# Residual sums, the second pair's weight sums and low parts on GpSimd around the first layer norm

### What does this kernel compute?

```python
mix = (g[:, :, 0] * (o_sw @ lw['w_up_sw'])
       + g[:, :, 1] * (o_h @ lw['w_up_hg'])
       + g[:, :, 2] * (o_m @ lw['w_up_mx']))
h = layer_norm(ALPHA * x + mix @ lw['w_o'], lw['ln1_w'], lw['ln1_b'])
ff_gate, ff_up = jnp.split(h @ lw['w_ffn_in'], 2, axis=-1)
y = layer_norm(ALPHA * h + (jax.nn.silu(ff_gate) * ff_up) @ lw['w_ffn_out'], lw['ln2_w'], lw['ln2_b'])
```

### Which lines change?

The sum of x's high and low part is formed on GpSimd during the last branch, so that an evacuation of "o" is one VectorE step. The second pair's (q = 1) four weight sums and four low parts, and the low parts of the third and fourth input sums, are formed on GpSimd. One part of the first half's norm stands one tile later in the schedule, so that a weight split comes ahead of it, and the steps between the norm and the first pairs are re-ordered.

```diff
-                  if q or what not in ("pair_hi", "combine", "pair_lo")]
+                  if q > 1 or what not in ("pair_hi", "combine", "pair_lo")]
...
                     if kind[:4] == "gate" and cc == 0:
                         steps += [("branch", br, j) for j in range(4)]
+                        if br == 2:
+                            steps += [("residual", cc) for cc in range(KT)]
...
     extras = {(KT - 3, 1): [("parts", 1, 0)], (KT - 4, 1): [("var", 1, 0), ("norm", 1, 0, 0)],
-              (KT - 5, 1): [("norm", 1, 0, 1)]}
+              (KT - 6, 1): [("norm", 1, 0, 1)]}
...
+    steps += [("second_combine", x) for x in ("S1", "S3", "S2", "S4")]
     late.append(out(first[2], late="all"))
-    steps.append(("x_sums", 0))
+    steps += [("x_sums", 0), ("pair_hi", "S1", 0)]
     out(first[3])
     steps += late[0]
-    steps += [("x_sums", 1), ("pair_hi", "S1", 0)]
+    steps += [("pair_hi", "A0", 1), ("second_lo", "A0"), ("x_sums", 1)]
     out(first[4])
     steps += late[1]
-    steps += [("x_sums", 2), ("pair_hi", "S24", 0)]
+    steps += [("pair_hi", "S24", 0), ("pair_hi", "S1", 1), ("second_lo", "S1")]
     out(first[5])
-    steps += [("pair_lo", "S1", 0), ("pair_lo", "A0", 0), ("pair_lo", "S24", 0), ("pair_hi", "A1", 0)]
-    for key in ffn_order(1):
-        out(key)
-    steps += [("x_sums", 3), ("pair_lo", "A1", 0)]
+    steps += [("x_sums", 2), ("pair_lo", "S1", 0), ("pair_lo", "A0", 0), ("pair_hi", "A1", 0),
+              ("pair_hi", "S24", 1), ("second_lo", "S24")]
+    second = ffn_order(1)
+    out(second[0])
+    steps.append(("pair_lo", "S24", 0))
+    out(second[1])
+    steps += [("x_sum_lo", 2), ("x_sums", 3), ("pair_lo", "A1", 0), ("x_sum_lo", 3), ("pair_hi", "A1", 1),
+              ("second_lo", "A1")]
...
+            def second_combine(name):
...
+                pool.tensor_tensor(out, x, y, op).then_inc(combined_second, 1)
+
+            def second_low(group):
+
+                pool.wait_ge(pair_hi, HI_NO[group, 1])
...
+                pool.tensor_tensor(out, x, f32(hi), ALU.subtract).then_inc(pair_lo_second, 1)
...
+                elif s[0] == "residual":
+                    c = s[1]
+                    if c == 0:
+                        pool.wait_ge(branch_split, 12)
+                        pool.wait_ge(state_out[0], 32)
+                        pool.wait_ge(state_out[1], 32)
+                    pool.tensor_tensor(Y[1][:, c, :], f32(XL[:, c, :]), f32(XH[:, c, :]), ALU.add)\
+                        .then_inc(residual, 1)
...
+                elif s[0] == "x_sum_lo":
+                    t = s[1]
+                    pool.wait_ge(x_sum_hi, t + 1)
+                    pool.tensor_tensor(TSL[:, t], TS[:, t], f32(TSH[:, t]), ALU.subtract).then_inc(x_sum_lo_pool, 1)
...
-                    dve.scalar_tensor_tensor(out=y, in0=f32(XL[:, idx, cols]), scalar=ALPHA, in1=bank,
-                                             op0=ALU.mult, op1=ALU.add).then_inc(bank_free[b], 1)
+                    dve.wait_ge(residual, idx + 1)
+                    dve.scalar_tensor_tensor(out=y, in0=y, scalar=ALPHA, in1=bank, op0=ALU.mult, op1=ALU.add)\
+                        .then_inc(bank_free[b], 1)
                     out_saved(dve, key)
-                    dve.scalar_tensor_tensor(out=y, in0=f32(XH[:, idx, cols]), scalar=ALPHA, in1=y,
-                                             op0=ALU.mult, op1=ALU.add).then_inc(y_ready, 1)
+                    dve.engine_nop().then_inc(y_ready, 1)
...
-                for t in {1: (0,), 3: (1, 2, 3)}.get(i, ()):
+                for t in {1: (0,), 3: (1,)}.get(i, ()):
```

More of the change, by code:

```diff
@@ L447 @@
             _no[_s[1:]] = len(_no) + 1
+SECOND_LO = [s[1] for s in SCHEDULE if s[0] == "second_lo"]
 Y_NO = {}
@@ L653, in build_decoder_layer @@
         hidden_ready, hidden_hi, hidden_split = (sem(n) for n in ("hidden_ready", "hidden_hi", "hidden_split"))
-        bias_step, x_sum, x_sum_hi, x_sum_lo = (sem(n) for n in ("bias_step", "x_sum", "x_sum_hi", "x_sum_lo"))
+        bias_step, x_sum, x_sum_hi, x_sum_lo, x_sum_lo_pool = (
+            sem(n) for n in ("bias_step", "x_sum", "x_sum_hi", "x_sum_lo", "x_sum_lo_pool"))
         gate_in, up_in = ([sem(f"{n}{i}") for i in range(k)] for n, k in (("gate_in", 2), ("up_in", 3)))
@@ L658, in build_decoder_layer @@
             sem(n) for n in ("snapped", "summed_c11", "summed_c12", "summed_c22", "pair_silu"))
-        tiles_summed = sem("tiles_summed")
+        tiles_summed, residual = sem("tiles_summed"), sem("residual")
+        combined_second, pair_lo_second = sem("combined_second"), sem("pair_lo_second")
         ln_lo = [sem(f"ln_lo{i}") for i in range(2)]
@@ L715, in product_done, with combine_done @@
             eng.wait_ge(product, PRODUCT_NO[name, q])
+        def combine_done(eng, name, q):
+            if q == 1:
+                eng.wait_ge(combined_second, {"S1": 1, "S3": 2, "S2": 3, "S4": 4}[name])
+            else:
+                eng.wait_ge(combined, COMBINE_NO[name, q])
         def saved(eng, *what):
@@ L937, in pair_product @@
                     "P6": (TSH[:, 1], TSL[:, 1]), "P7": (TSH[:, 2], TSL[:, 2]), "P4": (TSH[:, 3], TSL[:, 3])}[name]
-                sums = {"P5": 1, "P6": 2, "P7": 3, "P4": 4}.get(name)
+                sums = {"P5": (x_sum_lo, 1), "P6": (x_sum_lo, 2), "P7": (x_sum_lo_pool, 1),
+                        "P4": (x_sum_lo_pool, 2)}.get(name)
                 if q == 0 and sums:
-                    pe.wait_ge(x_sum_lo, sums)
+                    pe.wait_ge(*sums)
                 first = name in ("P1", "P5", "P2")
@@ L959, in pair_product @@
                     bank = BANK[odd]
-                pe.wait_ge(pair_lo, LO_NO[group, q])
+                if q == 1:
+                    pe.wait_ge(pair_lo_second, SECOND_LO.index(group) + 1)
+                else:
+                    pe.wait_ge(pair_lo, LO_NO[group, q])
                 for k in range(KH):
@@ L1437, in load_states @@
                 load(state_in[h % 2], SIN[h % 2][:], a["state_in"][:, h].rearrange("b d e -> d b e"))
+            def second_combine(name):
+                gate, up = A0[1], A1[1]
+                s1, s2, s4 = (SS[1][:, i] for i in range(3))
+                if name == "S1":
+                    pool.wait_ge(up_in[1], 16)
+                    out, x, y, op = s1, up[:, 0:KH, :], up[:, KH:KT, :], ALU.add
+                elif name == "S3":
+                    pool.wait_ge(gate_in[1], 16)
+                    pool.wait_ge(combined_second, 1)
+                    out, x, y, op = up[:, 0:KH, :], gate[:, 0:KH, :], up[:, 0:KH, :], ALU.subtract
+                elif name == "S2":
+                    out, x, y, op = s2, s1, gate[:, 0:KH, :], ALU.subtract
+                else:
+                    pool.wait_ge(combined_second, 3)
+                    out, x, y, op = s4, gate[:, KH:KT, :], s2, ALU.subtract
+                pool.tensor_tensor(out, x, y, op).then_inc(combined_second, 1)
+            def second_low(group):
+                pool.wait_ge(pair_hi, HI_NO[group, 1])
+                ph = PH[1]
+                if group == "A0":
+                    pool.wait_ge(combined_second, 4)
+                    out, x, hi = A0L[1][:, :, :], A0[1][:, :, :], ph[:, 0:2].rearrange("p s k n -> p (s k) n")
+                elif group == "S1":
+                    out, x, hi = SSL[1][:, 0], SS[1][:, 0], ph[:, 4]
+                elif group == "S24":
+                    out, x, hi = SSL[1][:, 1:3], SS[1][:, 1:3], ph[:, 5:7]
+                else:
+                    out, x, hi = A1L[1][:, :, :], A1[1][:, :, :], ph[:, 2:4].rearrange("p s k n -> p (s k) n")
+                pool.tensor_tensor(out, x, f32(hi), ALU.subtract).then_inc(pair_lo_second, 1)
             pool.wait_ge(pv_ready, n_att)
@@ L1490, in _ @@
                     last_sum[half] = n_sums
+                elif s[0] == "second_combine":
+                    second_combine(s[1])
+                elif s[0] == "second_lo":
+                    second_low(s[1])
+                elif s[0] == "x_sum_lo":
+                    t = s[1]
+                    pool.wait_ge(x_sum_hi, t + 1)
+                    pool.tensor_tensor(TSL[:, t], TS[:, t], f32(TSH[:, t]), ALU.subtract).then_inc(x_sum_lo_pool, 1)
                 elif s == ("hidden_hi", LATE_HI[-1]):
@@ L1698, in pair_split @@
                 elif group == "S1":
-                    act.wait_ge(combined, COMBINE_NO["S1", q])
+                    combine_done(act, "S1", q)
                     if q >= 2:
@@ L1703, in pair_split @@
                 elif group == "S24":
-                    act.wait_ge(combined, COMBINE_NO["S4", q])
+                    combine_done(act, "S4", q)
                     if q >= 2:
@@ L1708, in pair_split @@
                 else:
-                    act.wait_ge(combined, COMBINE_NO["S3", q])
+                    combine_done(act, "S3", q)
                     if q >= 2:
@@ L2021, in x_sums @@
                     ins.then_inc(x_sum, 1)
```

(4 more changed lines are left out.)

### What does the profiler show before the change?

How to read it: one execution, slowest core, us unless ns; L and a number is a source line. 1 busy time by engine, 2 the same in 40 slices (tenths; PEclk the granted TensorE clock), 3 DMA queues, 4 the chain that set the end, 5 groups by cost and what they waited for, 6 DMA issues and landing times.

```text
span 1061.2 us, 20906 instructions
## 1 busy us (share of the span) xinstructions
PE 1010.1 (95%) x8486; PEld 970.0 (91%) x8486; DVE 700.3 (66%) x1148; ACT 452.9 (43%) x872; POOL 160.4 (15%) x242
## 2 busy tenths in 40 slices
PE   6799999999999999999999989799999999999994
PEld 6799888988999998889999988799999999999993
DVE  5932466446778789756646588888887886632446
ACT  3633455443445554225222266555455455311221
POOL 2612000012065454510000120000000000000004
PEclk9999999999999999999999999999999999999998
DMA  9446221236322222442322453033233332323432
GB/s 286 98 128 233 61 59 42 60 96 198 106 74 68 61 62 60 127 124 66 94 81 80 140 151 88 21 99 100 81 111 89 87 113 75 115 74 91 137 97 90
DMA packets 167454, 106.73 MB, mean 101 GB/s; under 512 B 12072, under 2 KB 161248, under 8 KB 167344
## 3 DMA queue, kind: packets, MB, share of 16 engines
q1 hardware_dynamic: 161584, 85.01, 28.3%
q0 software_dynamic: 5120, 18.03, 5.4%
q10 hardware_dynamic: 656, 2.36, 0.6%
HBM read 99.42 MB, written 6.95 MB: 100 GB/s over the span
## 4 chain that ended last, share of the span: by engine, by line
PE 79%; DVE 12%; ACT 4%; issue 3%; DMA 1%; POOL 1%; SPq 1%; DVEq 0%; ACTq 0%; POOLq 0%
PE bank L870 13%; PE bank L871 12%; PE bank L872 12%; PE bank L963 7%; PE bank L966 7%; PE bank L965 7%; PE bank L920 3%; PE bank L918 3%; PE bank L919 3%; DMA w_raw<-in_w_mem_kv 1%; ACT w_hi L1537 1%; DVE decay_q L2191 1%; ACT probs L1586 1%; PE bank L986 1%; PE bank L1074 1%
## 5 line engine op out<-in xcount | busy, mean ns | idle before, releaser
L870 PE MATMUL bank<-x_lo,w_hi 128*128 128x288 f32 x864 | 263.2, 305 | 5.3 <-ACT w_hi L1537 3.0
L871 PE MATMUL bank<-x_hi,w_lo 128*128 128x288 f32 x864 | 254.5, 295 | 0.0
L872 PE MATMUL bank<-x_hi,w_hi 128*128 128x288 f32 x864 | 254.4, 294 | 0.0
L870 PEld LDWEIGHTS bank<-x_lo,w_hi 128*128 128x128 f32 x864 | 162.8, 188 | 14.1 <-issue 11.3
L871 PEld LDWEIGHTS bank<-x_hi,w_lo 128*128 128x128 f32 x864 | 162.4, 188 | 0.1
L872 PEld LDWEIGHTS bank<-x_hi,w_hi 128*128 128x128 f32 x864 | 162.1, 188 | 0.0
L785 DVE TENSOR_TENSOR w_lo<-w_raw,w_hi 128x1024 fp32r<-128x1024 f32 x82 | 102.3, 1251 | 63.4 <-ACT w_hi L1537 63.2
L1537 ACT ACTIVATE w_hi<-w_raw 128x1024 fp32r<-128x1024 f32 x88 | 92.5, 1054 | 62.3 <-PE bank L872 38.8
L963 PE MATMUL bank<-x_sum_lo,pair_hi 128*128 128x288 f32 x320 | 95.4, 298 | 7.0 <-DVE hidden L1973 3.5
L966 PE MATMUL bank<-x_sum_hi,pair_hi 128*128 128x288 f32 x320 | 94.9, 297 | 0.0
L785 DVE TENSOR_TENSOR w_lo_out<-w_raw_out,w_hi_out 128x1024 fp32r<-128x1024 f32 (+1 forms) x30 | 35.3, 1178 | 70.1 <-ACT w_hi_out L1537 69.8
(11 more groups left out here) (341 smaller groups left out, 2489.2 us busy)
## 6 DMA issues: line engine op xcount, KB each, us to landing
w_raw<-in_w_in SPq DMA_DIRECT2D x46, 512.0 KB, 3.9
up_weights<-in_w_ffn_in SPq DMA_DIRECT2D x20, 512.0 KB, 4.0
gate_weights<-in_w_ffn_in SPq DMA_DIRECT2D x20, 512.0 KB, 5.1
w_raw_out<-in_w_ffn_out SPq DMA_DIRECT2D x20, 512.0 KB, 4.0
w_raw<-in_w_o SPq DMA_DIRECT2D x14, 512.0 KB, 3.8
w_raw<-in_w_mem_kv SPq DMA_DIRECT2D x8, 512.0 KB, 5.9
mem_ring<-in_mem_k_s POOLq DMA_DIRECT2D x8, 512.0 KB, 4.8
mem_ring<-in_mem_v_s POOLq DMA_DIRECT2D x8, 512.0 KB, 4.3
```

Of the source, the lines that this page charges most:

```text
L870: pe.matmul(bank[:, 0:n], wh, lo, start=(i == 0), stop=False)
L871: pe.matmul(bank[:, 0:n], wl, hi, start=False, stop=False)
L872: mm = pe.matmul(bank[:, 0:n], wh, hi, start=False, stop=(i == len(parts) - 1))
```

### How fast was the old version?

| | |
|---|---|
| timed runs | 1064.91, 1065.91, 1069.04 us |
| profiled execution, its own time as span | 1061.2 us |
| PE busy | 1010.1 us (95%) |
| DVE busy | 700.3 us (66%) |
| ACT busy | 452.9 us (43%) |
| POOL busy | 160.4 us (15%) |
| mean granted TensorE clock | 0.990 |
| 618 to 640 us: PE, DVE, POOL busy | 18.58, 18.63, 5.07 us of 22 |
| 640 to 660 us: PE, DVE, POOL busy | 17.37, 16.01, 0.00 us of 20 |
| 660 to 692 us: PE, DVE, POOL busy | 26.06, 27.65, 0.00 us of 32 |

### What happened to the run time?

About level: a run takes 0.42% more time than it did.

The changed kernel took 1071.11 us (median of 7 runs, 1070.0 to 1075.39); the kernel before, run beside it, took 1066.53 us (1064.91 to 1070.3). The ratio is 1.0042, 95% interval 1.0022 to 1.0062: slower by about 4.5 us.

What follows compares the result with a forecast made beforehand. TensorE was taken as the limit around the first layer norm except for waits of 7.9 us together. Gains 1.8 + 1.5 + 0.7 + 0.6, less 1.0, rounded up to about 4.5 us, gave 1061.4 us, range 1056.5 to 1066.5.

Steps and rivals of the forecast that it cites:

- The residual sums lie in a stage that TensorE bounds and cost nothing: Third branch of the attention part: forming the residual sums on GpSimd there was claimed to cost no time.
- About 1 us was taken off for GpSimd's subtractions beside VectorE: Norm and first pairs: some 16 us of GpSimd subtractions beside VectorE's were claimed to cost about 1 us.
- The estimate of 2.8 us for a low part of 1024 columns: Low parts moved to GpSimd: about 2.8 us each, estimated from 288 columns taking 0.80 us.
- 1 to 2 us were expected before the first product: Before the first pair product: re-ordered steps let VectorE empty the bank earlier, gaining 1 to 2 us of a 3.5 us wait.
- half of a 1.4 us wait: Around the first layer norm: TensorE's 1.4 us wait for a low part of weights was to lose about half.
- The moved split and the shorter evacuations: First layer norm: split moved forward, four late evacuations each lose about 0.46 us; second half's norm starts about 1.8 us earlier.
- 1.8 + 1.5 + 0.7 + 0.6 - 1.0: Whole gain: earlier norm 1.8, first product 1.5, weights' low part 0.7, smaller waits 0.6, less 1.0 for GpSimd beside VectorE.
- The 0.9 us that round it up to 4.5: End of the sum: rounding up to about 4.5 us for what the shorter pause may spare.
- the 0.6 for smaller waits: Stretch around the first layer norm: smaller waits of TensorE were to give 0.6 us.
- The rival that was named: Last input-sum or second pair's low parts come late from GpSimd, holding VectorE up too: about 1070.5 us; slower by over 0.5%: 0.06.
- The chance of 0.06: Whole kernel: the chance given to ending slower by over 0.5%.

### Why was the prediction wrong?

The prediction was 1061.4 us, 4.5 us faster; the kernel became about 4.5 us slower. The main cause of the measured 0.42% is the work that was given to GpSimd, at two places. In the traces it stands beside VectorE steps that read two operands from SBUF, and holds them up. The low parts and sums of the second pair cost the larger share by the point estimates: with them, and ScalarE's splits for them, back where they were, the kernel took 1065.71 us, 1.0001 of before, against 1.0042 for the change. The residual sums, back to back, cost less: moved alone to GpSimd they made the kernel before 1.0025 times as long. With the sums one by one and the second pair back on VectorE the rest of the change was a gain, 0.9959 (0.9944 to 0.9975). That each of the two is a loss is shown by the times: with either one put back to that last kernel the ratio is 1.0001 (0.9979 to 1.0022, the sums back to back) or 1.0016 (0.9998 to 1.0035, the second pair on GpSimd), above its interval. Which one is larger is not certain, and which of the hold-ups makes the second pair's share is not shown: with the longest one gone, that of the fourth input sum, the kernel still took 1070.81 us.

- "The residual sums lie in a stage that TensorE bounds and cost nothing": this step failed. The prediction took a stage where TensorE is always busy for one with slack on VectorE; the slack there is per evacuation, not per stage. Eight sums on GpSimd ran for 13.1 us without a pause, a weight subtraction that came in between took 7.41 us in place of 1.23, TensorE waited 4.5 us for the evacuation behind it, and its granted clock then stood at the lower level (1.2 of 2.4 GHz; 0.83 in the mean of 20 us). The stage, the third branch of the attention part, took 80.26 us in place of 73.18. With the same sums one per gate tile it took 73.20 us.
- About 1 us was taken off for GpSimd's subtractions beside VectorE: right mechanism, size too small, about 4.4 us by the ratios with and without the second pair's work (1.0042 and 1.0001). The estimate of 2.8 us for a low part of 1024 columns was near (2.40 to 3.37 us). But only the smallest collisions cost the 0.5 us that the prediction had read in the trace of the kernel before (an input sum of four steps took 2.27 us in place of 1.80), and the second pair's four weight sums on GpSimd were left out. Beside them the first pair's four weight sums took 6.4 us in place of 2.7, so that the second half's norm began 2.0 us after its factor was there; the fourth input sum took 6.03 us in place of 1.79. The stretches around them grew by 1.9 and 4.1 us.
- 1 to 2 us were expected before the first product, and half of a 1.4 us wait. The 3.5 us pause became two of 2.5 and 1.3 us, and in place of the 1.4 us came 4.9 us for ScalarE's first snapshot (its copy of a product out of the bank), which in ScalarE's order stands behind the split of the delayed fourth input sum. With GpSimd's low parts started after that sum, the 4.9 us were gone.
- The moved split and the shorter evacuations: right in kind. The 3.0 us wait vanished and the stretch from the first centering to the second fell from 28.79 to 27.54 us, 1.25 where 1.8 was expected; in three other kernels with the same steps up to there it took 28.46 to 28.60 us, so most of the 1.25 is not certain. Part of the gain turned into a 1.7 us wait of TensorE for GpSimd's sum for the mean, which took 1.78 us beside a weight subtraction, where 0.80 is its time alone. And the second half's scaling, held up by the weight sums, began 37.4 us after the first centering, 36.8 in the kernel before: later, where 1.8 us earlier was forecast.
- The terms of the sum, 1.8 + 1.5 + 0.7 + 0.6 - 1.0, make 3.6 us. The 0.9 us that round it up to 4.5, and the 0.6 for smaller waits, rest on no row, and no run shows them.
- The rival that was named, GpSimd's chain delivering late and holding VectorE up (1070.5 us), came out in its second half: TensorE never waited for a low part that GpSimd made, VectorE was what GpSimd held. That its time was near, 1071.11 us, is in part luck, as it left out the stall in the third branch. The chance of 0.06 was that of a loss of over 0.5%; the measured 0.42%, like the rival's own time, lies within 0.5%, which had 0.53.

The Trainium skill, page "SBUF — State Buffer", section "Who interferes with whom", says that a VectorE instruction with two SBUF inputs contends with a GpSimd instruction that reads SBUF, while one with at most one SBUF input, outside the two-port modes, does not. The trace agrees: the weight subtraction of 7.41 us reads two operands from SBUF, and in the kernel with the residual sums back on VectorE, centering, which reads one operand from PSUM, took 3.01 us for its eight steps with GpSimd's weight sum inside it, which took 1.29 us; those are the times of both alone, 3.00 and 1.28 us.

### What carries over to other kernels?

Before moving elementwise work from VectorE to GpSimd, look at what VectorE does at that moment. If it runs a step with two SBUF operands, that step can lose the time that the move was to save, and more when GpSimd has several instructions ready in a row. Give such work to stretches where VectorE reads PSUM or idles, pace it with one wait per piece, as with one sum per gate tile here, and price a collision by the whole run of GpSimd instructions that can stand ahead of the critical step. A stage bound by TensorE is no free place: ask how late its tightest evacuation may be.

### What did the runs show of the hardware?

One VectorE subtraction waited through the rest of one GpSimd sum and four whole ones (arrival at 516.61 us, the eighth sum's end at 522.93); it took 7.41 or 7.42 us in each of the four traces with the eight sums back to back. The page "SBUF — State Buffer" of the Trainium skill, section "Who interferes with whom", has the loser wait for the instruction that holds the port; here the measurement decides, the wait lasted for a run of five. It is not so in every run of GpSimd instructions. At the head of the same eight sums, where VectorE had two subtractions one behind the other, the engines took turns:

```profile
509.83 2.36 POOL L1538 TENSOR_TENSOR pre_norm<-x_lo,x_hi 128x576 f32<-128x576 f32 x1 [44.02 <-DVE branch_lo L2455]
512.15 2.43 POOL L1538 TENSOR_TENSOR pre_norm<-x_lo,x_hi 128x576 f32<-128x576 f32 x1
```

```profile
510.80 2.47 DVE L802 TENSOR_TENSOR w_lo<-w_raw,w_hi 128x1024 fp32r<-128x1024 f32 x1
```

They did so with the weight sums of the first two pairs too, at 1.6 to 1.8 us a step. What decides between the two is not shown; in each case of turns VectorE had its next step ready. The idle 4.5 us cost more than 4.5: the third branch grew by 7.1 us, since for 5 us behind the pause the matmuls started every 0.24 us in place of 0.13 to 0.14.
